# Spreading parameter rows with 128-row products from a zero-step column

**Trace summary.** One profiled execution on the slowest core, in us unless ns is written; L12 is line 12 of the kernel. 1 busy time (PEld: TensorE's weight loads), 2 busy tenths in 40 slices (PEclk: granted clock), 3 DMA queues, 4 the chain that ended last, 5 costly groups with the idle time before them and its releaser, 6 DMA issues.

```text
span 518.9 us, 6150 instructions; the slowest of 8 cores (516.7 to 519.8 us)
## 1 busy us (share of the span) xinstructions
PE 484.0 (93%) x2316; PEld 388.2 (75%) x2316; DVE 414.5 (80%) x372; ACT 351.7 (68%) x367; POOL 85.8 (17%) x83
## 2 busy tenths in 40 slices
PE   0987999999999979999999989989999899999995
PEld 0865888878889757777778777767778678778883
DVE  3664777675596579999978799999999979898873
ACT  3565678656753549876777498867877389777741
POOL 0123222232400017121000032234110010000000
PEclk9998899999999999999999999999999999999998
DMA  7993444755984569999999999999999989999801
GB/s 206 277 304 122 161 161 124 217 164 188 303 284 162 188 240 297 340 330 338 337 338 338 335 332 332 342 330 340 287 289 303 299 274 326 334 342 337 282 0 40
DMA packets 22701, 136.81 MB, mean 264 GB/s; under 512 B 2688, under 2 KB 3216, under 8 KB 8080
## 3 DMA queue, kind: packets, MB, share of 16 engines
q1 hardware_dynamic: 22432, 135.76, 80.3%
q0 software_dynamic: 240, 0.66, 0.5%
HBM read 135.89 MB, written 0.52 MB: 263 GB/s over the span
## 4 chain that ended last, share of the span: by engine, by line
PE 40%; DVE 25%; issue 22%; DMA 6%; ACT 3%; POOL 1%; SPq 1%; DVEq 0%; POOLq 0%
DVE low L417 16%; PE ps L437 11%; PE ps L439 11%; PE ps L438 11%; DMA xt_raw<-xt 6%; DVE silu L1399 2%; PE ps L694 1%; SPq L496 1%; DVE hid L1476 1%; PE ps L737 1%; DVE vt L1411 1%; DVE vt L1414 1%; POOL xt_raw L1509 1%; DVE ht_lo L1425 1%; DVE a_lo L1366 1%
## 5 line engine op out<-in xcount | busy, mean ns | idle before, releaser
L417 DVE TENSOR_TENSOR low<-raw,high 128x2048 fp32r<-128x2048 f32 x114 | 262.0, 2339 | 3.3 <-ACT high L412 3.3
L412 ACT ACTIVATE high<-raw 128x2048 fp32r<-128x2048 f32 x114 | 215.3, 1910 | 17.6 <-PE ps L439 17.6
L437 PE MATMUL ps<-high,a_hi 128*128 128x512 f32 (+1 forms) x352 | 139.4, 396 | 16.6 <-DVE low L430 12.1
L439 PE MATMUL ps<-high,a_lo 128*128 128x512 f32 (+1 forms) x352 | 135.0, 383 | 0.0
L438 PE MATMUL ps<-low,a_hi 128*128 128x512 f32 (+1 forms) x352 | 134.8, 383 | 0.0
L437 PEld LDWEIGHTS ps<-high,a_hi 128*128 128x128 f32 x352 | 66.9, 190 | 34.2 <-DVE low L430 12.1
L439 PEld LDWEIGHTS ps<-high,a_lo 128*128 128x128 f32 x352 | 66.7, 190 | 13.3
L438 PEld LDWEIGHTS ps<-low,a_hi 128*128 128x128 f32 x352 | 67.0, 190 | 11.6
L437 PE MATMUL ps<-high,ht_hi 128*128 128x512 f32 x136 | 55.0, 404 | 0.7 <-DVE ht_lo L1425 0.7
L438 PE MATMUL ps<-low,ht_hi 128*128 128x512 f32 x136 | 53.8, 396 | 0.0
L439 PE MATMUL ps<-high,ht_lo 128*128 128x512 f32 x136 | 53.7, 395 | 0.0
(11 more groups left out here) (175 smaller groups left out, 632.0 us busy)
## 6 DMA issues: line engine op xcount, KB each, us to landing
raw<-w SPq DMA_DIRECT2D x114, 1024.0 KB, 10.9
raw<-w SPq DMA_DIRECT2D x8, 512.0 KB, 10.2
xt_raw<-xt SPq DMA_DIRECT2D x7, 512.0 KB, 8.5
xr<-x SPq DMA_DIRECT2D x7, 512.0 KB, 4.9
xr<-x SPq DMA_DIRECT2D x7, 256.0 KB, 5.1
xt_raw<-xt SPq DMA_DIRECT2D x2, 256.0 KB, 6.3
h<-x SPq DMA_DIRECT2D x1, 512.0 KB, 16.2
mask_stage<-level_masks SPq DMA_DIRECT2D x1, 512.0 KB, 17.1
```

The costliest lines, as they stand in the source:

```text
L412: nc.scalar.activation(w_hi(u), w_raw(u), ACT.Copy).then_inc(hi_done, 1)
L417: nc.vector.tensor_tensor(w_lo(u), w_raw(u), f32(w_hi(u)), ALU.subtract).then_inc(lo_done, 1)
L437: pe.matmul(out, s_hi, m_hi, start=first, stop=False)
L439: return pe.matmul(out, s_lo, m_hi, start=False, stop=last)
```

**Timings so far.**

| | before |
|---|---|
| time, median of 3 runs (lowest, highest) | 534.31 us (520.12, 534.36) |
| profiled execution, time | 521.57 us |
| its span on the slowest core | 518.9 us |
| TensorE busy | 484.0 us (93%) |
| TensorE weight loads | 388.2 us (75%) |
| VectorE busy | 414.5 us (80%) |
| ScalarE busy | 351.7 us (68%) |
| GpSimd busy | 85.8 us (17%) |
| HBM over the span | 263 GB/s |

**Reference program.**

```python
for i in range(DEPTH):                       # DEPTH = 2, D = 1024
    y = rms_norm(h, norm_mix[i])
    y = gla_mixer(y, ...) if i == 0 else gmlp_mixer(y, ...)
    h = h + y
    h = h + swiglu(rms_norm(h, norm_ffn[i]), w_gate[i], w_up[i], w_down[i])
return rms_norm(h, norm_final)

def gmlp_mixer(h, w_in, b_in, ln_g, ln_b, w_s, b_s, w_out):   # E = 3072
    z = gelu(h @ w_in + b_in)
    u, v = z[..., :E], z[..., E:]
    v = layer_norm(v, ln_g, ln_b)
    sv = (w_s * causal) applied to v by groups and chunks of 128, + b_s
    return (u * sv) @ w_out
```

**Patch.** The parameter table gets 128 rows, the upper 64 of them zero. The one-hot tiles and the casts that made them are gone: the identity table `pick`, now padded to 128 rows, is cast once to float32r (`row_pick`), and each spread product takes one column of it with a step of zero as its 128x128 stationary. TensorE's waits for the one-hot tiles become two waits ahead of the first spread.

```diff
-        row_parts = place("row_parts", PHASE_AT + 68 * KB, [2 * ROWS, BANK], FR)
-        one_hot = place("one_hot", PHASE_AT + 70 * KB, [2 * ROWS, 3, P], FR)
-
-        pick = place("pick", SMALL, [2 * ROWS, ROWS])
+        row_parts = place("row_parts", PHASE_AT + 68 * KB, [P, BANK], FR)
+        pick = place("pick", PHASE_AT + 70 * KB, [P, ROWS])
+        row_pick = place("row_pick", PHASE_AT + 70 * KB + 128, [P, ROWS], FR)
...
                 if step in SPREAD_AT:
                     n = SPREAD_AT[step]
-                    pe.wait_ge(row_lo_done, 1)
-                    pe.wait_ge(one_hot_done, n + 1)
+                    if n == 0:
+                        pe.wait_ge(row_lo_done, 1)
+                        pe.wait_ge(rows_padded, 1)
+                        pe.wait_ge(row_picked, 1)
+                    kind, i, _ = SPREAD[n]
+                    row = ROW_AT[kind] + i
                     wait(pe, row_kept, n)
-                    pe.matmul(ps[:, 7, :], one_hot[:, n % 3, :], row_parts[:, :], start=True, stop=True).then_inc(row_spread, 1)
+                    pe.matmul(ps[:, 7, :], row_pick[:, row:row + 1].to_broadcast([P, P]), row_parts[:, :], start=True,
+                              stop=True).then_inc(row_spread, 1)
...
-                        nc.scalar.activation(row_parts[:, :], row_stage[:, :], ACT.Copy).then_inc(row_hi_done, 1)
+                        nc.scalar.activation(row_parts[0:2 * ROWS, :], row_stage[:, :], ACT.Copy).then_inc(row_hi_done, 1)
...
                         dve.wait_ge(row_hi_done, 1)
-                        nc.vector.tensor_tensor(row_parts[ROWS:, :], row_stage[ROWS:, :], f32(row_parts[ROWS:, :]), ALU.subtract
-                                                ).then_inc(row_lo_done, 1)
+                        nc.vector.memset(f32(row_parts[2 * ROWS:, :]), 0.0).then_inc(rows_padded, 1)
+                        nc.vector.tensor_tensor(row_parts[ROWS:2 * ROWS, :], row_stage[ROWS:, :],
+                                                f32(row_parts[ROWS:2 * ROWS, :]), ALU.subtract).then_inc(row_lo_done, 1)
...
-            def choose_row(n):
-
-                if n < len(SPREAD):
-                    kind, i, _ = SPREAD[n]
-                    row = ROW_AT[kind] + i
-                    wait(pool, row_spread, n - 2)
-                    nc.gpsimd.tensor_copy(one_hot[:, n % 3, :], pick[:, row:row + 1].to_broadcast([2 * ROWS, P])
-                                          ).then_inc(one_hot_done, 1)
...
                         pool.wait_ge(rows_ld, 48)
-                        for n in range(2):
-                            choose_row(n)
-
+                        nc.gpsimd.tensor_copy(row_pick[:, :], pick[:, :]).then_inc(row_picked, 1)
...
-        "pick": np.concatenate([np.eye(ROWS, dtype=np.float32)] * 2, 0),
+        "pick": np.concatenate([np.eye(ROWS, dtype=np.float32)] * 2 + [np.zeros((P - 2 * ROWS, ROWS), np.float32)], 0),
```

More of the change, by code:

```diff
@@ L325, in build_program @@
             sem(n) for n in ("silu_done", "hid_done", "ht_turned", "ht_hi_done", "ht_lo_done"))
-        rows_ld, row_hi_done, row_lo_done, one_hot_done, row_spread, row_kept = (
-            sem(n) for n in ("rows_ld", "row_hi_done", "row_lo_done", "one_hot_done", "row_spread", "row_kept"))
+        rows_ld, row_hi_done, row_lo_done, rows_padded, row_picked, row_spread, row_kept = (
+            sem(n) for n in ("rows_ld", "row_hi_done", "row_lo_done", "rows_padded", "row_picked", "row_spread",
+                             "row_kept"))
         biased, gelu_done, v_stat, mv_done, v_ms, v_rstd = (
@@ L1548, in norm_root @@
                 nc.gpsimd.tensor_tensor(nrstd[:, n - 1:n], nms[:, n - 1:n], minus_half[:, 0:1], ALU.pow).then_inc(n_rstd, 1)
-            def choose_row(n):
-                if n < len(SPREAD):
-                    kind, i, _ = SPREAD[n]
-                    row = ROW_AT[kind] + i
-                    wait(pool, row_spread, n - 2)
-                    nc.gpsimd.tensor_copy(one_hot[:, n % 3, :], pick[:, row:row + 1].to_broadcast([2 * ROWS, P])
-                                          ).then_inc(one_hot_done, 1)
-            def choose_ahead(*step):
-                if step in SPREAD_AT:
-                    choose_row(SPREAD_AT[step] + 2)
             pool.wait_ge(h_added, 2)
@@ L1572, in _ @@
                 for item, j in order:
-                    choose_ahead(phase, item, j, "in" if (phase, item, j, "in") in SPREAD_AT else "after")
                     if phase == "m" and (item, j) == ("v", EJ - 1):
@@ L1588, in _ @@
                                                 ).then_inc(ws_lo_done, 1)
-                    if (phase, item, j, "in") in SPREAD_AT:
-                        choose_ahead(phase, item, j, "after")
             norm_root(4)
```

**Estimate beforehand.** TensorE and VectorE were taken to set the end in turn. Gains of 3.6 us (FFNs) and 2.4 us (later gMLP), less a partly hidden memset and cast, made about 5.5 us from the 520.1 level: 514.8 us, range 510 to 520.5.

**After the run.** New time over old: 1.0178, so slower.

| | before | changed |
|---|---|---|
| time, median of 4 runs (lowest, highest) | 527.33 us (520.12, 534.36) | 528.77 us (527.93, 530.21) |
| ratio changed to before, as compared | | 1.0178 (95%: 1.0134 to 1.0222) |
| profiled execution, time | 521.57 us | 528.3 us |
| spans of its cores (page's core) | 516.7 to 519.8 us (518.9) | 512.9 to 526.5 us (526.5) |

The medians differ by 1.4 us. The ratio sets the two faster executions of before (520.12 and 520.34 us) beside two of the changed kernel (529.24 and 529.75 us) in which six and two cores ran at a lowered clock, because not one of the changed kernel's six executions on this chip was free of such cores. So it is no measure of the work that the change added or removed.

A forecast was written before the change was run, and what follows sets the result against it.

The forecast's parts named there:

- The step that failed is the choice of the level: Whole kernel: of three earlier runs, two near 534 us and one at 520.1, the forecast is for the 520.1 level.
- That the break goes with the row count: TensorE around the 26 spreads: the break goes once all products have 128 rows, 26 x 0.4 us, at most 10.4 us.
- That GpSimd's casts are worth nothing: GpSimd's casts mostly wait and no instruction is seen waiting for them, so they were given no gain.
- The strongest way to the other side, a zero-step stationary that loads slowly: Spread weight loads: slow loading keeps the break or widens it by 0.1 us each, giving 520 to 523 us.
- Full gain for the nine spreads in the two FFNs, none for the five beside the v panels: Both FFNs: 9 spreads gain in full, 3.6 us; the 5 beside the gMLP layer's v panels gain nothing.
- Half the gain for the twelve later gMLP spreads, 2.4 us: gMLP layer behind the v panels, where the chain runs over VectorE's low cuts: half gain for 12 spreads, 2.4 us.
- One memset and one cast, under 1 us: One added VectorE memset and one GpSimd cast cost under 1 us, partly hidden.
- The sum of 5.5 us: Whole kernel: 6.0 us of spread gains less the partly hidden memset and cast, about 5.5 us.

**Why the prediction was wrong.**

The forecast was 514.8 us, in 510 to 520.5; the kernel took 528.77 us.

**The main cause** is TensorE's granted clock. In each of six executions two to six cores were granted 0.81 for part of the time; in the profiled one it stood there for 159 us on cores 4 to 7, and cost them 11.4 us (524.4 against 513.0 us) over the first FFN (FFN 0) and the v panels of the gMLP layer. With all streamed weights zero no core fell to 0.81 and the changed kernel took 518.31 us, the kernel before 520.35 us on the same chip.

**The step that failed is the choice of the level.** The forecast took the full-clock level of one execution of before, 520.1 us, for the changed kernel, though two of the three executions then known took some 534 us. The changed kernel ran on this chip at the lowered level in six executions of six. No step of the forecast asked what level the change would meet, or whether closing TensorE's breaks (the time that it loses around a product of 64 rows among products of 128) would change what is granted. It does: on two chips that lowered every execution, the changed kernel's mean clock was 0.015 and 0.016 lower than that of before. With 64-row products put back in FFN 0 alone the time at 0.81 there went from 89 to 76 us, while in the gMLP layer it stayed at 94 against 93 us (one execution each). Even so the change was a gain on both chips, 0.9% and 0.7%.

What is not shown is that the change brought the 0.81 on the chip of the first comparison. Two of four executions of before took 534.3 us there. The clocks of these two are not on record; if they were at 0.81 too, the like comparison is 528.8 against 534.3 us, a gain of 1.0%. In the changed kernel's profile the lowered clock set in at 198 us on core 7, and the first changed product stood at 214.9 us. Six in six against two in four is too little to call it the change's doing.

The Trainium skill, "TensorE: Matmul & The Clock Gate", in Part 1 on the HAM clock gate, tells of a peak-current limiter that takes a whole die to 13/16 of its clock once a third core on it starts dense products, and says that it is data-dependent and that zeroed inputs run unthrottled. By that rule the traces agree in the level (0.81) and in the zeros (no stretch at 0.81 in either kernel). They differ in two things that it states: the whole die, and for as long as the load lasts. Here pairs of cores fell alone (one execution had cores 4 and 5 at 0.953 and 0.949, cores 6 and 7 at 0.987), and the clock came back after 159 us while TensorE stayed busy for all of the next 20 us.

**That the break goes with the row count: right.** Three product starts around a spread took 1.09 us before and 0.69 us after, and FFN 0 fell from 100.9 to 98.1 us for its seven spreads. With the spread products cut back to 64 rows and nothing else undone, 9.5 us of idle time came back on one core and the time went from 540.24 to 544.19 us. The Trainium skill, "TensorEngine Tiling (Array Packing)", Key Properties, says that a change of tiling mode drains TensorE; if a product of 64 rows among products of 128 is such a change, the 0.4 us per spread agree.

**That GpSimd's casts are worth nothing: right.** With the casts kept and 128-row one-hot tiles the kernel took 540.02 us, with them gone 540.24 us.

**The strongest way to the other side, a zero-step stationary that loads slowly: it did not come.** A load took 188 ns in the median, the other 128-row loads 190 ns on the page of before.

**Full gain for the nine spreads in the two FFNs, none for the five beside the v panels: right at equal clock.** 2.8 us in FFN 0 and 0.8 us in FFN 1, and 44.5 to 44.4 us. But with zero weights seven of eight cores paid 1.6 us in FFN 1 for 3.4 us at a clock of 0.5 (96.4 against 94.8 us).

**Half the gain for the twelve later gMLP spreads, 2.4 us: wrong.** It was at most 0.2 us between cores without a stretch at 0.5 (79.14 against 78.96 us) and 1.0 us between cores with one (80.1 against 79.1 us). VectorE was busy for 76 of the 79 us there in both kernels, and on a core of before without such a stretch VectorE's low cuts alone were 46.8% of that stage's chain of waits, with no product of the weights or of a spread in it. The chain did run over VectorE there, as read; the mistake was to take half of the saving for what comes through where VectorE sets the length. TensorE reached the spread behind the `ln_g` copy earlier and waited 3.88 us instead of 1.54 us for it.

**One memset and one cast, under 1 us: right.** The memset took 0.49 us on VectorE; GpSimd's cast of 1.87 us has nobody waiting for it.

**The sum of 5.5 us** should have given 514.6 us from 520.1, not 514.8. That the four full-clock cores of the profiled execution seem to confirm it, with 5.7 us between the medians of their spans, was luck. Between the means of the same cores it is 4.5 us (518.4 and 513.9 us), and 2.0 us of that lies ahead of FFN 0 (187.4 us before, 185.4 us after), where no changed product stands, where the cores of one execution differ by 2.9 and 3.8 us, and where the two kernels with zero weights differ by 0.1 us. The stages with spreads gave these cores 2.7 us. Without any stretch at 0.5 they would give at most 3.9 us: 2.8 in FFN 0, 0.8 in FFN 1, 0.1 in the v panels and 0.2 behind them. With zero weights and full clock the whole change was worth 2.0 us on one chip.

**What to carry to other kernels.**

A product with fewer rows than its neighbours costs TensorE a break, here 0.4 us for each of 64 rows among those of 128; padding the table with zero rows closes it for one memset. Before such a saving is counted, look at the granted clock of each core and at every execution on record: where it can fall, a denser TensorE can bring a lower clock with it (0.015 and 0.016 lower here), so forecast both levels and compare executions only at the same one. And where another engine is busy nearly all of a stage, as VectorE is here for 76 of 79 us, an earlier TensorE makes a longer wait and no earlier end. Stretches at half clock came more often with the longer wait here (one or two on each of eight cores against one core of eight, with zero weights); why they also came more often in FFN 1 stays open.

**What the runs showed of the hardware.**

- The same kernel (before) took 520 to 534 us at first, and 542 to 568, 543 to 565 and 559 to 565 us on the three chips of the experiments; on the first of these the mean granted clock was 0.911 to 0.920 in the executions of 542 to 548 us and 0.876 in that of 568.0 us. The times differ by up to ten times the effect of the change.
- Cores fall to 0.81 in pairs: cores 0 and 1, 2 and 3, 4 and 5, 6 and 7 had nearly the same mean clock in each execution (0.952 and 0.952 against 0.987 and 0.984 on one die of the changed kernel at 529.24 us; 0.856 and 0.856, 0.879 and 0.882, 0.926 and 0.929, 0.907 and 0.905 in an execution of before at 559.5 us).
- Closed breaks lengthen the time at 0.81 in their own stage: +13 us in FFN 0 for seven spreads, while the stages around it kept theirs within 4 us (one execution each).
